# One more pair of column blocks in seven half products: the first third of the second FFNs of a two-layer hybrid trunk

## The chip, the cores and the metric

The kernel runs on one core of a Trainium2 chip. The metric is the device time of one execution in microseconds (us). Five engines work side by side, each through its own list of instructions in order: TensorE (PE) multiplies into PSUM banks of 512 float32 columns, VectorE (DVE) and ScalarE (ACT) read and write SBUF and PSUM, GpSimd (POOL) works in SBUF alone, and SyncE (SP) issues the weight loads. They meet only in semaphores.

## The reference, cut to what matters

Two layers. Each runs a half-step feed-forward network (FFN), a mixing block of four branches, and a second half-step FFN. The change touches the second FFN of each layer only.

```python
D_MODEL, SEQ, DEPTH, D_FF = 1024, 512, 2, 2816

def rms_norm(x, gain):
    xf = x * lax.rsqrt(jnp.mean(x * x, axis=-1, keepdims=True) + NORM_EPS)
    return xf * gain

def swiglu(x, w1, w3, w2):
    return (jax.nn.silu(x @ w1) * (x @ w3)) @ w2

for l in range(DEPTH):
    x = x + 0.5 * swiglu(rms_norm(x, ffn1_norm[l]), ffn1_w1[l], ffn1_w3[l], ffn1_w2[l])
    ...                                     # mixing block
    x = x + 0.5 * swiglu(rms_norm(x, ffn2_norm[l]), ffn2_w1[l], ffn2_w3[l], ffn2_w2[l])
```

## The kernel before, in words

**Tiling.** x, and the normalised input h, are kept transposed: 8 tiles of 128 model features by 512 tokens. The hidden width 2816 is 22 tiles of 128, taken in thirds of 8, 8 and 6. A *lot* is one 512 KB load of weights, 8 blocks of 128x128, that gives one output tile. Lots pass through a ring of four slots (`raw`, `w_hi`, `w_lo`); the outputs of lots go through banks 0 to 3 in turn. An *up pair* is two neighbouring lots: one of w1 and one of w3 for the same hidden tile, which silu and a product make into one tile of g. Each third is first J up pairs and then 8 down lots.

**Precision.** Every product is three matmuls: high part by high part, low by high, high by low. The high part is a rounding copy (`high`, L562, by ACT); the low part is the difference (`low_of`, L567, by DVE or POOL). So a plain lot (`gemm`, L651 to L655) is 8 blocks x 3 = 24 matmuls of 512 columns, and a plain pair 48.

**Seven half products.** A *halved* pair treats its two lots and the two halves of the tokens as a 2x2 product and computes it with 7 products of half size instead of 8, each 4 blocks x 3 = 12 matmuls of 256 columns (`half`, L700 to L704). It needs four sums of weights, T1, T3, T2, T4 (`add_t` by DVE into banks 5 and 7, L2421 to L2431; rounded by ACT in `round_t`, L1692, into `t_hi`; low parts by DVE in `low_t`, L2437, into `t_lo`), and four sums of h, made once per FFN (`sums_of_h`, L2454 to L2463; rounded in `round_s`, L1758). PE's order for the first halved pair is q1, q5, q6, q2, q7; from the second on it is q1, q3 of the pair before, q5, q6, q4 of the pair before, q2, q7. Three of these wait for other engines within the pair: q6 for `copy_x` (ACT, L1707), which copies q1's result to a second bank; q7 for `take_y` (DVE, L2512), which itself waits for q6 and for `copy_v` (ACT, L1712); and q1 for the low part of the pair's first lot, made by POOL in `lows_of_pair`.

**Start of the second FFN.** `PLAIN_PAIRS` gives, for each FFN, layer and third, how many pairs are plain. For the second FFN it is (3, 0, 0) in both layers: in the first third, pairs 0 to 2 are plain and pairs 3 to 7 halved. The lots of the first third are called n, n+1, ... here. Around the three plain pairs the order is written out by hand in `three_plain`, once for ACT and once for DVE. Rms-norm is applied late: h holds x times the gain, its sums of squares go through PE (`norm_sums`, behind lots n and n+1), ACT makes `rstd` by Ln and Exp (`rstd_of`), and `pair_of_plain` (L2502, L2504) multiplies by rstd as it evicts the banks of a plain pair. ACT then applies silu (L1717), DVE multiplies (`multiply`, L2468), and ACT rounds g (`round_g`, L1721). The table of ScalarE changes three times there: Ln, Exp, Silu.

**Loads.** SP loads a lot into its slot when the low part of the slot's last lot is made, and, if that lot was in a halved pair, also when that pair's T4 is summed (`lot_in`).

Of the kernel before, what the change touches and what calls it, by code (L numbers as in the profile page):

```python
# [31 lines left out]


HALF = SEQ // 2
PLAIN_PAIRS = (((6, 0, 6), (3, 0, 6)), ((3, 0, 0), (3, 0, 0)))
DOWN_HALVED = ((), (0, 1))
DOWN_ORDER = (0, 4, 1, 5, 2, 6, 3, 7)
DOWN_LEAD = 2
# [180 lines left out]
def trunk(nc, x_in, positions, w_lots, par_in, s5_in, con_in, gamma_in, out, s5_taps, s5_ud, s5_wd):  # L219
# [5 lines left out]
    with ctx:  # L225
# [196 lines left out]
        S = {}  # L422
# [23 lines left out]
        def slot(n):  # L446
            return (n + OUT.layer * NLOT) % 4

        def R(r):
            return 3 * OUT.layer + r  # L450
# [107 lines left out]
        def high(act, n, k0=0):  # L558
            s = slot(n)
            slot_used(act, n)  # L560
            raw_ready(act, n)
            act.activation(w_hi[:, s, k0:KT], raw[:, s, k0:KT], AFT.Copy).then_inc(S["hi_done"], 1)  # L562
# [1082 lines left out]
        def _(act):  # L1645
# [114 lines left out]
            def plain(n, i, g):  # L1760
# [3 lines left out]
                split_hi(act, n + 5)  # L1764
                round_g(i, g)

            def three_plain(n, g, which):

                whole = 0 in DOWN_HALVED[which]
                high_sum(2 * which)  # L1770
                round_s(which)
                high(act, n + 4)
                high(act, n + 5)
                rstd_of(2 * which)
                silu(n, 0, g)
                round_g(0, g, whole)
                high(act, n + 6)
                round_weights(n + 6)
                silu(n + 2, 1, g)
                round_g(1, g, whole)  # L1780
                silu(n + 4, 0, g)
# [95 lines left out]
            def ffn2():  # L1877
                g0 = G(1)
                for th, J in enumerate(THIRDS):
                    n, i0 = FIRST_LOT[1][th], PLAIN_PAIRS[1][OUT.layer][th]  # L1880
                    if th == 0:
                        three_plain(n, g0, 1)
                    halved(n, i0, J, g0, th in DOWN_HALVED[1])
                    n, g0 = n + 2 * J, g0 + J
                    if th in DOWN_HALVED[1]:
                        down_halved(1, th, n, g0)
                    elif OUT.layer < DEPTH - 1:
                        for j in range(KT):
                            split_hi(act, n + j + 4)
                            tile_of(3, j, (OUT[n + j], 0))  # L1890
                    else:
                        for j in range(4):
                            split_hi(act, n + j + 4)
# [445 lines left out]
        def _(dve):  # L2339
# [6 lines left out]
            V = dve  # L2346
# [12 lines left out]
            def low_sum(r):  # L2359
                V.wait_ge(S["sum_hi_done"], R(r))  # L2360
                V.tensor_tensor(sum_lo[:, :], sq_sum[:, :], sum_hi[:, :].bitcast(f32), SUB).then_inc(S["sum_lo_done"], 1)
# [87 lines left out]
            def sums_of_h(which):  # L2449
                V.wait_ge(S["x3_in_xcopy"], hn_at(which, KT - 1))  # L2450
                hn_of = hn if which else hn_first
                one, two = slice(0, HALF), slice(HALF, SEQ)
                a11, a12, a21, a22 = hn_of[0][:, :, one], hn_of[1][:, :, one], hn_of[0][:, :, two], hn_of[1][:, :, two]
                TT(sm[S1][:, :, :], a21, a22, SUB).then_inc(S["x7_in_t_sum"], 1)  # L2454
                TT(sm[S3][:, :, :], a11, a21, SUB).then_inc(S["x7_in_t_sum"], 1)
                V.wait_ge(S["x7_in_t_sum"], s_at(which, S1))
                TT(sm[S2][:, :, :], sm[S1][:, :, :], a11, SUB).then_inc(S["x7_in_t_sum"], 1)
                V.wait_ge(S["x7_in_t_sum"], s_at(which, S2))
                TT(sm[S4][:, :, :], a12, sm[S2][:, :, :], ADD).then_inc(S["x7_in_t_sum"], 1)
                V.wait_ge(S["x7_in_t_sum"], s_at(which, S4))  # L2460
                for j in S_SUMS:
                    V.wait_ge(S["x0_in_t_hi"], s_at(which, j))
                    TT(s_lo[j][:, :, :], sm[j][:, :, :], s_hi[j][:, :, :].bitcast(f32), SUB).then_inc(S["w0_in_t_lo"], 1)  # L2463
# [34 lines left out]
            def pair_of_plain(n, i):  # L2498

                ta, tb, q = OUT[n], OUT[n + 1], i % 2  # L2500
                wait_out(V, ta)
                TT(silu_a[:, q], bank[ta % 4][:, :], rstd[:, :], MUL).then_inc(S["free%d" % (ta % 4)], 1)  # L2502
                wait_out(V, tb)
                TT(gated[:, q], bank[tb % 4][:, :], rstd[:, :], MUL).then_inc(S["free%d" % (tb % 4)], 1)  # L2504
                wait_taken(V, tb)
# [93 lines left out]
            def plain(n, i, g):  # L2599
# [9 lines left out]
                split_lo(V, n + 5)  # L2609
                low_g(i, g)  # L2610

            def three_plain(n, g, which):

                whole = 0 in DOWN_HALVED[which]
                low_sum(2 * which)
                sums_of_h(which)
                V.wait_ge(S["lo_done"], LOT(n + 4))
                low_of(V, n + 4)
                low_of(V, n + 5)
                V.wait_ge(S["rstd_ready"], R(2 * which + 1))  # L2620
                pair_of_plain(n, 0)
                multiply(0, g, whole)
                if not whole:
                    low_g(0, g)
                weights_t(n + 6)
                pair_of_plain(n + 2, 1)
                multiply(1, g, whole)
                if not whole:
                    low_g(1, g)
                pair_of_plain(n + 4, 2)  # L2630
                multiply(2, g, whole)
# [151 lines left out]
            def ffn2():  # L2783
                g0 = G(1)
                for th, J in enumerate(THIRDS):
                    n, i0 = FIRST_LOT[1][th], PLAIN_PAIRS[1][OUT.layer][th]
                    if th == 0:
                        three_plain(n, g0, 1)
                    halved(n, i0, J, g0, th if th in DOWN_HALVED[1] else None)
                    n, g0 = n + 2 * J, g0 + J  # L2790
                    final = OUT.layer == DEPTH - 1 and th == len(THIRDS) - 1
                    if th in DOWN_HALVED[1]:
                        down_halved(1, th, n)
                        continue
                    for j in range(KT - 1 if final else KT):
                        down(n, j, 0)
                        split_lo(V, n + j + 4)
                        if not final:
                            tile_of(3, j)
                    if final:  # L2800
                        for part in range(2):
                            t, tok = OUT[n + KT - 1] + part, slice(HALF * part, HALF * (part + 1))
                            wait_out(V, t)
                            V.scalar_tensor_tensor(x[:, KT - 1, tok], bank[t % 4][:, 0:HALF], 0.5, x[:, KT - 1, tok],
                                                   MUL, ADD).then_inc(S["free%d" % (t % 4)], 1)
# [677 lines left out]
```

## Time and profile before

| | |
|---|---|
| median of 3 runs | 2742.47 us (2742.37 to 2743.11) |
| the profiled execution's own time | 2742.97 us |
| its span in the trace | 2741.2 us |
| PE busy | 2735.9 us, 16342 matmuls |
| DVE, ACT, POOL busy | 1927.5, 1374.6, 970.2 us |
| DMA queues | 285.19 MB, mean 104 GB/s |

Times of rows are microseconds from the start of the span. 1.8 us of the profiled time lie outside the span. A matmul's recorded length is longer than the spacing of two starts, since matmuls overlap; the pace is read from starts. Short overlaps are also seen on DVE and ACT, so there too a step is the distance of two starts. In the timeline each row is: start, length, engine, line, operation, output<-input, partitions x elements, count, and in brackets the idle time before it with what ended it.

### The profile page before, as it was taken

To read this page: it belongs to the slowest core of one execution; us is meant where nothing else is said; L and a number is where in the kernel's file an instruction comes from. 1 tells how busy PE (TensorE), PEld (TensorE's weight loads), DVE (VectorE), ACT (ScalarE), POOL (GpSimd) and SP (SyncE) were. 2 spreads that over 40 slices of the span, in tenths; PEclk is the share of its full clock that TensorE was granted. 3 is DMA by queue.
4 is the path that set the end of the run, shared out by engine and by line. 5 is a ranking of instruction groups with operands and counts; after the bars stand their busy time and mean duration, and the time that the engine had idled before them with its cause. 6 is when DMAs were issued, how large, how long until landed. Compare 5 with 4: busy or idle time off the path is not lost.

```text
span 2741.2 us, 42858 instructions
## 1 busy us (share of the span) xinstructions
PE 2735.9 (100%) x16342; PEld 2344.8 (86%) x16342; DVE 1927.5 (70%) x3192; ACT 1374.6 (50%) x2215; POOL 970.2 (35%) x482
## 2 busy tenths in 40 slices
PE   9999999999999999999999999999999999999999
PEld 8898888777788889999998988887777888899998
DVE  7686857885667447888785778578856674588885
ACT  6353444655355446455563534446553653454553
POOL 0134824433343442232121357244333434432331
PEclk9999999999999999999999999999999999999999
DMA  5333583222222223233332335732222222323322
GB/s 171 108 107 117 150 181 109 78 76 70 85 85 85 85 93 101 93 116 105 108 108 93 116 115 156 175 108 78 77 70 80 90 81 89 97 93 104 108 102 100
DMA packets 113262, 285.19 MB, mean 104 GB/s; under 512 B 35632, under 2 KB 45360, under 8 KB 112560
## 3 DMA queue, kind: packets, MB, share of 16 engines
q1 hardware_dynamic: 113072, 282.61, 33.2%
q8 instruction: 125, 2.05, 0.3%
q14 instruction: 65, 0.53, 0.1%
HBM read 268.93 MB, written 9.44 MB: 102 GB/s over the span
## 4 chain that ended last, share of the span: by engine, by line
PE 99%; DVE 0%; DMA 0%; ACT 0%; issue 0%; SPq 0%; ACTq 0%; DVEq 0%
PE bank L653 21%; PE bank L654 21%; PE bank L655 21%; PE bank L702 8%; PE bank L703 8%; PE bank L704 8%; PE bank L679 1%; PE bank L680 1%; PE bank L681 1%; PE bank L1117 1%; PE bank L1136 1%; PE bank L1151 1%; PE bank L886 1%; PE bank L1250 1%; PE bank L1104 0%; PE bank L1309 0%
## 5 line engine op out<-in xcount | busy, mean ns | idle before, releaser
L495 POOL TENSOR_TENSOR w_lo<-raw,w_hi 128x1024 fp32r<-128x1024 f32 x208 | 519.9, 2503 | 872.1 <-ACT w_hi L487 872.1
L653 PE MATMUL bank<-h_hi,w_hi 128*128 128x512 f32 x1504 | 593.3, 395 | 0.5 <-DVE silu_a L2502 0.3
L655 PE MATMUL bank<-h_hi,w_lo 128*128 128x512 f32 x1504 | 585.9, 390 | 0.0
L654 PE MATMUL bank<-h_lo,w_hi 128*128 128x512 f32 x1504 | 585.8, 390 | 0.0
L567 POOL TENSOR_TENSOR w_lo<-raw,w_hi 128x1024 fp32r<-128x1024 f32 (+1 forms) x138 | 253.0, 1854 | 765.7 <-DVE bank L2423 695.3
L487 ACT ACTIVATE w_hi<-raw 128x1024 fp32r<-128x1024 f32 x294 | 309.3, 1056 | 287.6 <-PE bank L655 249.6
L653 PEld LDWEIGHTS bank<-h_hi,w_hi 128*128 128x128 f32 x1504 | 282.3, 188 | 65.7 <-issue 7.1
L655 PEld LDWEIGHTS bank<-h_hi,w_lo 128*128 128x128 f32 x1504 | 282.3, 188 | 59.9
L654 PEld LDWEIGHTS bank<-h_lo,w_hi 128*128 128x128 f32 x1504 | 282.5, 188 | 56.4
L1692 ACT ACTIVATE t_hi<-bank 128x512 fp32r<-128x512 f32 x276 | 162.6, 599 | 207.1 <-DVE bank L2421 61.7
L653 PE MATMUL bank<-g_hi,w_hi 128*128 128x512 f32 x570 | 222.1, 390 | 0.0
L654 PE MATMUL bank<-g_lo,w_hi 128*128 128x512 f32 x570 | 221.9, 389 | 0.0
L655 PE MATMUL bank<-g_hi,w_lo 128*128 128x512 f32 x570 | 221.7, 389 | 0.0
L2437 DVE TENSOR_TENSOR t_lo<-bank,t_hi 128x512 fp32r<-128x512 f32 x276 | 189.7, 689 | 37.7 <-ACT t_hi L1692 26.6
L702 PE MATMUL bank<-s_hi,t_hi 128*128 128x256 f32 x732 | 206.7, 282 | 0.0
L704 PE MATMUL bank<-s_hi,t_lo 128*128 128x256 f32 x732 | 206.4, 282 | 0.0
L703 PE MATMUL bank<-s_lo,t_hi 128*128 128x256 f32 x732 | 206.4, 282 | 0.0
L562 ACT ACTIVATE w_hi<-raw 128x1024 fp32r<-128x1024 f32 (+1 forms) x184 | 163.1, 893 | 77.5 <-PE bank L704 61.0
L495 DVE TENSOR_TENSOR w_lo<-raw,w_hi 128x1024 fp32r<-128x1024 f32 x86 | 128.8, 1497 | 52.6 <-ACT w_hi L487 52.5
L702 PEld LDWEIGHTS bank<-s_hi,t_hi 128*128 128x128 f32 x732 | 140.5, 192 | 0.5 <-DVE bank L2512 0.5
L704 PEld LDWEIGHTS bank<-s_hi,t_lo 128*128 128x128 f32 x732 | 138.9, 190 | 0.0
L703 PEld LDWEIGHTS bank<-s_lo,t_hi 128*128 128x128 f32 x732 | 138.9, 190 | 0.0
(494 smaller groups left out, 6226.0 us busy)
## 6 DMA issues: line engine op xcount, KB each, us to landing
raw<-in_w_lots SPq DMA_DIRECT2D x478, 512.0 KB, 3.6
s_wd<-s_z SPq DMA_DIRECT2D x8, 512.0 KB, 2.7
s_t<-s_taps SPq DMA_DIRECT2D x16, 256.0 KB, 11.0
da_s<-da_qk SPq DMA_DIRECT2D x16, 256.0 KB, 4.1
x<-in_x SPq DMA_DIRECT2D x8, 256.0 KB, 5.5
raw_k<-in_w_lots SPq DMA_DIRECT2D x8, 256.0 KB, 5.8
s_w_im<-s_wd SPq DMA_DIRECT2D x32, 64.0 KB, 4.2
s_w_re<-s_wd SPq DMA_DIRECT2D x32, 64.0 KB, 3.0
```

The lines of the kernel that those rows point to most:

```text
L487: act.activation(w_hi[:, s], raw[:, s], AFT.Copy).then_inc(S["hi_done"], 1)
L495: eng.tensor_tensor(w_lo[:, s], raw[:, s], w_hi[:, s].bitcast(f32), SUB).then_inc(S["lo_done"], 1)
L562: act.activation(w_hi[:, s, k0:KT], raw[:, s, k0:KT], AFT.Copy).then_inc(S["hi_done"], 1)
L567: eng.tensor_tensor(w_lo[:, s, k0:KT], raw[:, s, k0:KT], w_hi[:, s, k0:KT].bitcast(f32), SUB).then_inc(S["lo_done"], 1)
L653: pe.matmul(b[:, :], w_hi[:, s, kw], xh[:, k], start=(k == 0), stop=False)
L654: pe.matmul(b[:, :], w_hi[:, s, kw], xl[:, k], start=False, stop=False)
L655: return pe.matmul(b[:, :], w_lo[:, s, kw], xh[:, k], start=False, stop=(k == nk - 1))
L702: pe.matmul(o, hi[:, k0 + k], x_hi[k], start=start and k == 0, stop=False, skip_group_check=True)
L703: pe.matmul(o, hi[:, k0 + k], x_lo[k], start=False, stop=False, skip_group_check=True)
L704: m = pe.matmul(o, lo[:, k0 + k], x_hi[k], start=False, stop=(k == 3), skip_group_check=True)
L1692: act.activation(t_hi[parity(n)][j][:, :, :], sums_bank(j), AFT.Copy).then_inc(S["x0_in_t_hi"], 1)
L2437: TT(t_lo[q][j][:, :, :], sums_bank(j), t_hi[q][j][:, :, :].bitcast(f32), SUB).then_inc(S["w0_in_t_lo"], 1)
```

## The change

The second FFN's first third gets 2 plain and 6 halved pairs in both layers, through a new order `two_plain` on ACT and on DVE. In it, T1 and T3 of pair 2 (lots n+4, n+5) are summed right behind the low parts of the sums of h, ahead of the eviction of lots n and n+1. The rest of the pair's weight sums stands between that eviction and the first `multiply`. PE, POOL and SP have no edited lines; they follow `PLAIN_PAIRS`.

```diff
-PLAIN_PAIRS = (((6, 0, 6), (3, 0, 6)), ((3, 0, 0), (3, 0, 0)))
+PLAIN_PAIRS = (((6, 0, 6), (3, 0, 6)), ((2, 0, 0), (2, 0, 0)))
...
+            def two_plain(n, g, which):
+
+                whole = 0 in DOWN_HALVED[which]
+                high_sum(2 * which)
+                round_s(which)
+                high(act, n + 4)
+                rstd_of(2 * which)
+                round_weights(n + 4)
+                silu(n, 0, g)
+                round_g(0, g, whole)
+                silu(n + 2, 1, g)
...
-                        three_plain(n, g0, 1)
+                        two_plain(n, g0, 1)
```

The lines above are ScalarE's; VectorE's are:

```diff
+            def two_plain(n, g, which):
+
+                whole = 0 in DOWN_HALVED[which]
+                low_sum(2 * which)
+                sums_of_h(which)
+                add_t(n + 4, T1)
+                add_t(n + 4, T3)
+                V.wait_ge(S["rstd_ready"], R(2 * which + 1))
+                pair_of_plain(n, 0)
+                low_t(n + 4, T1)
+                add_t(n + 4, T2)
+                low_t(n + 4, T3)
+                low_t(n + 4, T2)
+                add_t(n + 4, T4)
+                low_t(n + 4, T4)
+                multiply(0, g, whole)
+                if not whole:
+                    low_g(0, g)
+                pair_of_plain(n + 2, 1)
+                multiply(1, g, whole)
...
-                        three_plain(n, g0, 1)
+                        two_plain(n, g0, 1)
```

`round_weights(m)` on ACT is: round T1, round T3, `high(m + 1)` for the upper half of the lot, round T2, round T4. Behind `two_plain`, ACT goes on in `halved` with `high(n + 6)`, `copy_x(n + 4)`, `round_g(1)`, the roundings of T1 and T3 of pair 3, `high(n + 7)`, `copy_v(n + 4)`; DVE goes on with T1, T3 and the low part of T1 of pair 3, then `take_y(n + 4)`. In layer 0, POOL clears the semaphores of the mixing block behind the low parts of the first halved pair, after a wait for `round_g(0)`.

## Rows read from the trace of the kernel before

**Rows 1.** The page: busy time of the engines, and the granted clock in 40 slices.

```profile
PE 2735.9 (100%) x16342; PEld 2344.8 (86%) x16342; DVE 1927.5 (70%) x3192; ACT 1374.6 (50%) x2215; POOL 970.2 (35%) x482
...
PEclk9999999999999999999999999999999999999999
```

**Rows 2.** Waits of PE, whole run: who for whom, total us, times, longest.

```profile
PE bank L880 <- DVE roundc L3303: 1.1, 1, 1.1
```

**Rows 3.** Timeline of PE, layer 0: lot n+4, q1 of two pairs, q6, next q1.

```profile
1056.03 0.39 PE L653 MATMUL bank<-h_hi,w_hi 128*128 128x512 f32 x1
...
1066.91 0.28 PE L702 MATMUL bank<-h_hi,w_hi 128*128 128x256 f32 x1
...
1069.76 0.28 PE L702 MATMUL bank<-s_hi,t_hi 128*128 128x256 f32 x1
...
1074.03 0.28 PE L702 MATMUL bank<-h_hi,w_hi 128*128 128x256 f32 x1
...
1084.08 0.28 PE L702 MATMUL bank<-h_hi,w_hi 128*128 128x256 f32 x1
```

**Rows 4.** Timeline of DVE, layer 0, same stretch.

```profile
1049.31 2.35 DVE L567 TENSOR_TENSOR w_lo<-raw,w_hi 128x1024 fp32r<-128x1024 f32 x2
...
1053.04 0.69 DVE L2468 TENSOR_TENSOR g_whole<-gated,silu_a 128x512 f32<-128x512 f32 x1 [0.17 <-ACT silu_a L1717]
1053.64 0.69 DVE L2421 TENSOR_TENSOR bank<-raw 128x512 f32<-128x512 f32 x1
...
1055.86 0.69 DVE L2437 TENSOR_TENSOR t_lo<-bank,t_hi 128x512 fp32r<-128x512 f32 x1 [0.92 <-ACT t_hi L1692]
...
1060.53 0.68 DVE L2502 TENSOR_TENSOR silu_a<-bank,rstd 128x512 f32<-128x512 f32 x1
...
1067.11 0.69 DVE L2504 TENSOR_TENSOR gated<-bank,rstd 128x512 f32<-128x512 f32 x1 [3.84 <-PE bank L655]
1067.84 0.69 DVE L2468 TENSOR_TENSOR g_whole<-gated,silu_a 128x512 f32<-128x512 f32 x1
...
1071.47 0.43 DVE L2512 TENSOR_TENSOR bank<-v_sb,bank 128x256 f32<-128x256 f32 x1 [0.81 <-PE bank L704]
...
1081.78 0.42 DVE L2512 TENSOR_TENSOR bank<-v_sb,bank 128x256 f32<-128x256 f32 x1
...
1084.28 0.42 DVE L2516 TENSOR_TENSOR gated<-v_sb,bank 128x256 f32<-128x256 f32 x1 [0.99 <-PE bank L704]
```

**Rows 5.** Timeline of ACT, layer 0, same stretch.

```profile
1045.72 1.99 ACT L562 ACTIVATE w_hi<-raw 128x1024 fp32r<-128x1024 f32 x2
...
1052.30 0.64 ACT L1717 ACTIVATE silu_a<-silu_a 128x512 f32<-128x512 f32 x1 [0.76 <-DVE silu_a L2502]
...
1059.29 0.60 ACT L1692 ACTIVATE t_hi<-bank 128x512 fp32r<-128x512 f32 x1 [1.36 <-DVE bank L2431]
1061.24 0.63 ACT L1717 ACTIVATE silu_a<-silu_a 128x512 f32<-128x512 f32 x1 [1.35 <-DVE silu_a L2502]
...
1068.54 0.37 ACT L1707 ACTIVATE bank<-bank 128x256 f32<-128x256 f32 x1 [3.66 <-PE bank L704]
...
1070.82 0.39 ACT L1712 ACTIVATE v_sb<-bank 128x256 f32<-128x256 f32 x1
```

**Rows 6.** Timeline of ACT where Gelu follows copies, layer 0 mixing.

```profile
446.12 1.05 ACT L487 ACTIVATE w_hi<-raw 128x1024 fp32r<-128x1024 f32 x1
447.19 1.28 ACT L2059 ACT_TABLE_LOAD   x1
448.48 0.60 ACT L2059 ACTIVATE gel<-bank 128x512 f32<-128x512 f32 x1
```

**Rows 7.** The page, DMA issues: line, count, KB each, median us from issue to landing.

```profile
raw<-in_w_lots SPq DMA_DIRECT2D x478, 512.0 KB, 3.6
```

**Rows 8.** Timeline of POOL, layer 0: low parts of the second halved pair.

```profile
1069.82 3.67 POOL L567 TENSOR_TENSOR w_lo<-raw,w_hi 128x1024 fp32r<-128x1024 f32 x2 [10.64 <-DVE bank L2423]
```

**Rows 9.** Timeline of ACT, layer 1: the first `copy_x` of the second FFN.

```profile
2432.64 0.37 ACT L1707 ACTIVATE bank<-bank 128x256 f32<-128x256 f32 x1 [3.65 <-PE bank L704]
```

## The prediction

> **What bounds the kernel now.** I read the page first, for the busy shares and the clock, then the waits of TensorE, then the timelines of all engines at the start of the second FFN. PE is busy for 2735.9 of 2741.2 us at the full granted clock, and no other engine is above 71% [rows 1]. The longest wait of PE in the whole run is 1.1 us, at the very start [rows 2]; at the start of the second FFN it has none. So the kernel ends when PE's list ends. A change can win only by the matmul time that it removes, and loses every microsecond by which another engine comes late for PE. Both have to be read from the one place that changes; I take layer 0, and lots n, n+1, ... count from its first third.
>
> **What is removed.** A plain pair is 48 matmuls of 512 columns: from the start of lot n+4 at 1056.03 to the first half product at 1066.91, 10.88 us [rows 3]. A halved pair is 84 matmuls of 256 columns: from one q1 to the next, 1074.03 to 1084.08, 10.05 us [rows 3]. A half product is a seventh, 1.436 us. One pair converted in each layer gives 0.83 us, 1.66 us in both. It is not the eighth that the arithmetic drops, because the short matmuls run at 10.05/84 = 0.120 us for 256 columns and the long ones at 10.88/48 = 0.227 us for 512: more than half. This is the most that the change can give, 0.06% of the run.
>
> **What has to be ready earlier.** The first q1 moves from 1066.91 to 1056.03; lots n to n+3 stay where they are. The first halved pair is then pair 2, and its q6 is due two products behind q1, as now (1066.91 to 1069.76, 2.85 us) [rows 3], at 1058.88. q6 needs `copy_x` on ACT, which in the new order stands behind the weight sums, both silus, one rounding of g and one `high`. In the kernel before, ACT sat idle for 3.66 us ahead of that copy [rows 5], so nothing there was late. Now I follow the two lists, step by step; a step is the distance of two starts.
>
> 1. DVE comes free of the low parts of h's sums at 1049.31 [rows 4]. A 128x512 operation behind another takes 0.60 (1053.04 to 1053.64) [rows 4]. T1 starts at 1049.31, T3 at 1049.91, the evictions of n and n+1 at 1050.51 and 1051.11. rstd must be there by 1050.51: ACT makes two `high` from 1045.72 in 1.99 [rows 5], now one, and Ln, a table load of 1.28 [rows 6] and Exp, each taken like a silu's 0.64 [rows 5], end near 1049.3. Not late.
> 2. Behind the second eviction the next operation starts 0.73 later (1067.11 to 1067.84) [rows 4]: low part of T1 at 1051.84. From there to ACT's rounding of T4 both engines work in turns, and the same sequence took 1055.86 to 1059.29, 3.43 us [rows 4, 5]. T4 is rounded at 1055.27, and DVE is free at 1051.84 + 4.67 = 1056.51 (1055.86 to 1060.53) [rows 4].
> 3. Now silu. Exp was the last function, so a table load is due, and I have to say where. Before, it stood behind Exp and was covered by the wait for DVE. The rows of Gelu show a load directly ahead of the function that needs it, behind a copy that needed none [rows 6]. So I put it behind the rounding of T4: 1055.27 + 0.60 + 0.03, then 1.28, silu at 1057.19. Here it covers nothing, and DVE waits for it.
> 4. `multiply` starts 0.74 behind silu (1052.30 to 1053.04) [rows 4, 5]: 1057.93. The eviction of n+2 follows at 1058.53, the second silu 0.71 behind it (1060.53 to 1061.24) [rows 4, 5]: 1059.24. The first rounding of g fits in between.
> 5. `high(n+6)`: a silu is 0.63 long and ACT overlaps two instructions by some 0.1 (2 x 1.05 against 1.99) [rows 5, 6], so 1059.8; `copy_x` 0.95 later, 1060.75, its length 0.37 [rows 5], and 0.1 to hand over (silu ends at 1052.94, DVE starts at 1053.04). q6 starts at 1061.2 instead of 1058.88: PE waits 2.3 us.
>
> **What is late next.** `copy_v` starts 2.28 behind `copy_x` (1068.54 to 1070.82) [rows 5], at 1063.03; with 0.39 and the hand-over `take_y` starts at 1063.5 and is done at 1064.0; q7 is due at 1061.2 + 2.85 = 1064.05. Level, cost 0. The next `take_y` comes 10.31 later (1071.47 to 1081.78) [rows 4], done at 1074.3. q1 of pair 3 is at 1061.2 + 4.27 = 1065.5 (1069.76 to 1074.03) [rows 3], its q7 six products later at 1074.1. PE waits 0.2. Then DVE has 0.99 us in hand (the idle time ahead of 1084.28) [rows 4], and the lag is gone.
>
> **Edits with one answer.** POOL's low parts of the first halved pair: T3 is there at 1050.6, the two take 3.67 [rows 8], done at 1054.4 for q1 at 1056.03; cover 1.6 us. SP: the load of n+8 now waits for T4 of pair 2, near 1055.2; it lands within 3.6 [rows 7] and is first read behind pair 3's sums, near 1069. The conversion gives each halved pair behind it nothing new to do, and the swap of the two buffers of T (parity) moves no wait. The added pair gives DVE eight operations of 0.60 for T and takes two low parts (2.35 together) and whole evictions from it [rows 4]; outside the first 15 us this lies beside PE, since DVE still waits for PE in the steady pairs (0.99 us) [rows 4].
>
> **The sum.** Per layer -0.83 + 2.3 + 0.2 = +1.7 us. Layer 1 has the same timing: its first `copy_x` had 3.65 us of idle time ahead of it against 3.66 [rows 5, 9]. Together +3.4 us. Against the profiled execution, 2742.97, that is 2746.4; that execution is 0.5 us above the median of the runs, so I take 2745.9. The unknowns: the place of the load, worth 1.29 per layer; hand-overs and overlaps, some 0.3 per layer either way; a second round of lag in pair 4, 0 to 0.4 per layer. So 2744.3 to 2747.9 for this case.
>
> The Trainium skill (ScalarE: Activation LUTs, What ACT_TABLE_LOAD costs) adds a drain of about 1.38 us to each switch of tables. In the rows Gelu starts 0.01 us behind the end of the load [rows 6], so I do not count it. Counted, it would add 2.8 us over both layers: 2748.7.
>
> **The rivals.** *The load lies elsewhere or is covered* (behind Exp, as now). Then silu starts right behind T4's rounding, at 1055.9, and DVE, free at 1056.5, is the later one; all from step 4 on comes 1.29 earlier, and q6 at 1059.95 waits 1.1. Per layer -0.83 + 1.1 = +0.3: 2743.0. For it: nothing in the rows of Gelu, but there the copies before it were of another kind. Chance 0.10.
> *No wait at all*, because the chain is shorter than I make it: -1.66, 2740.8. It would have to be 2.3 us shorter, of 11.4. Chance 0.05.
> *POOL is late in layer 0* (the slower side). POOL clears the mixing block's semaphores behind the first halved pair, now after `round_g(0)`, which ends near 1059.3, and only then makes the low parts of pair 3. Its first is 1024 columns of the 1536, some 2.45 of the 3.67 us, and q1 of pair 3 is due at 1065.5. The trace shows no time for the clearing: it lies in 10.64 us of idle [rows 8], so it costs 0 to 10.6. From 3.8 us on PE waits, up to 6.9 us in layer 0: up to 2752.8. I take 0, since idle of that size is what a wait for T3 leaves. Chance 0.08.
> *The granted clock falls* to its lower level, 1.2 GHz, behind the new 2.3 us wait. The trace has full clock throughout, also behind the 1.1 us wait [rows 1, 2], so nothing shows it; if the 4.3 us from q6 to the next q1 ran at half pace, +4.3 per layer, 2754.5. Chance 0.04. The Trainium skill (TensorE: Matmul & The Clock Gate, HAM oscillation) says that idle gaps of PE between bursts can bring the lower level back; no run here shows it yet.
>
> **How the numbers follow.** The forecast has a chance of 0.70, the covered load 0.10, no wait 0.05, POOL 0.08, the clock 0.04; 0.03 is for what I do not see. A measurement of this kernel can tell about 0.2%, 5.5 us, from no change. The first three cases lie within it, but for a tail of the forecast where the chain is longer by over 1 us per layer (0.05). So same 0.79, slower 0.18, faster 0.03. The range: from the case without a wait, 2740.7, to 2748.4, the long end of the forecast with a little of POOL's.
>
> **What would show it.** Right: among the waits of PE in both second FFNs one of some 2.3 us at q6 (t_hi, s_hi, L702) for ACT's copy L1707, and a table load between T4's rounding and silu. 16342 + 2 x (84 - 48) = 16414 matmuls. From lot n to the second halved q1 the stretch is longer by the wait. Wrong: the load behind Exp and a wait near 1.1; no wait at q6; a wait at pair 3's q1 for POOL's w_lo; a clock below 1.00 in a slice around 1061 or 2425.

## The result: 4.9 us longer, and the profile after

| | before | after |
|---|---|---|
| median (20 runs each) | 2742.63 us (2742.04 to 2743.45) | 2747.53 us (2745.69 to 2748.35) |
| the profiled execution's own time | 2742.97 us | 2747.94 us |
| its span | 2741.2 us | 2745.9 us |
| lot n to first down lot, layer 0 | 83.20 us | 86.12 us |
| the same, layer 1 | 83.20 us | 84.84 us |

The ratio of the times is 1.0017, 95% interval [1.001, 1.0023]. The median lies inside the prediction's range, and the ratio below the 0.2% that it set as no change; the forecast was +3.4 us, the medians say +4.9. The 20 runs fall into two groups: 8 at 2745.69 to 2746.75 with a mean granted clock of 1.000, and 12 at 2747.15 to 2748.35 with 0.999. The profiled execution is of the second group. All 20 runs of the kernel before have 1.000; of 97 more that were taken beside the experiments none has 0.999, one has 0.949 (2746.41 us) and one, slow throughout and not compared, 0.929 (5324.7 us).

The page after, for [rows 1]:

```profile
PE 2735.7 (100%) x16414; PEld 2347.6 (85%) x16414; DVE 1931.6 (70%) x3212; ACT 1379.4 (50%) x2227; POOL 977.9 (36%) x486
...
PEclk9999999999999999999999999999999999999999
```

There are 72 matmuls more, as worked out, and they should take 1.66 us less, yet PE's busy time falls by only 0.2: for a while they run at a lower clock. Forty slices of 69 us are too coarse to show that; it needs a window of its own, below.

Waits of PE after, whole run, for [rows 2]; the columns are who for whom, us in total, times, the longest:

```profile
PE bank L702 <- ACT bank L1707: 4.0, 2, 2.0
PE bank L886 <- ACT w_hi_k L2340: 1.4, 1, 1.4
PE bank L880 <- DVE roundc L3336: 1.1, 1, 1.1
```

The first row is new: q6 waits for `copy_x`, once in each layer. The other two lie at the start of the run. That start varies from kernel to kernel: the wait at L886 is 0.6 before and between 0 and 1.4 in the kernels run here, and lot n of layer 0 starts between 1032.94 and 1034.08. In after it is at 1033.90, 0.12 later than before, and so is everything behind it that doesn't wait. So starts of two kernels are compared below by their distance from lot n.

Timeline of ACT after, layer 0, for [rows 5]:

```profile
1055.36 0.60 ACT L1692 ACTIVATE t_hi<-bank 128x512 fp32r<-128x512 f32 x1 [1.36 <-DVE bank L2443]
1055.98 1.28 ACT L1717 ACT_TABLE_LOAD   x1
1057.27 0.63 ACT L1717 ACTIVATE silu_a<-silu_a 128x512 f32<-128x512 f32 x1
...
1059.27 0.63 ACT L1717 ACTIVATE silu_a<-silu_a 128x512 f32<-128x512 f32 x1
1059.80 1.04 ACT L562 ACTIVATE w_hi<-raw 128x1024 fp32r<-128x1024 f32 x1
1060.75 0.36 ACT L1707 ACTIVATE bank<-bank 128x256 f32<-128x256 f32 x1
...
1063.05 0.38 ACT L1712 ACTIVATE v_sb<-bank 128x256 f32<-128x256 f32 x1
```

The table load stands between T4's rounding and silu. Timeline of DVE after, same stretch, for [rows 4]: DVE waits 1.25 us for the silu behind that load, and everything up to `copy_x` stands behind this.

```profile
1049.43 0.69 DVE L2433 TENSOR_TENSOR bank<-raw 128x512 f32<-128x512 f32 x1
...
1057.94 0.69 DVE L2480 TENSOR_TENSOR g_whole<-gated,silu_a 128x512 f32<-128x512 f32 x1 [1.25 <-ACT silu_a L1717]
...
1063.51 0.43 DVE L2524 TENSOR_TENSOR bank<-v_sb,bank 128x256 f32<-128x256 f32 x1 [0.64 <-ACT v_sb L1712]
```

Timeline of PE after, for [rows 3]: lot n, q1, the last matmul of q5 and the first of q6, then the start of q2, and the first down lot; behind them q6 in layer 1.

```profile
1033.90 0.39 PE L653 MATMUL bank<-h_hi,w_hi 128*128 128x512 f32 x1
...
1056.15 0.28 PE L702 MATMUL bank<-h_hi,w_hi 128*128 128x256 f32 x1
...
1058.88 0.28 PE L704 MATMUL bank<-s_hi,t_lo 128*128 128x256 f32 x1
1061.16 0.39 PE L702 MATMUL bank<-s_hi,t_hi 128*128 128x256 f32 x1 [2.01 <-ACT bank L1707]
...
1062.90 0.41 PE L702 MATMUL bank<-h_hi,w_hi 128*128 128x256 f32 x1
1063.12 0.41 PE L703 MATMUL bank<-h_lo,w_hi 128*128 128x256 f32 x1
...
1120.02 0.40 PE L653 MATMUL bank<-g_hi,w_hi 128*128 128x512 f32 x1
...
2428.22 0.39 PE L702 MATMUL bank<-s_hi,t_hi 128*128 128x256 f32 x1 [1.98 <-ACT bank L1707]
```

q6 starts at 1061.16. From 1062.90 two matmuls stand 0.22 us apart instead of 0.12. Windows of PE show why (columns: window, length, busy and count, granted clock, DMA share, GB/s):

```profile
1056.20:1058.80 2.60, 2.60 (x24) 1.00 0.92 304
...
1062.40:1063.40 1.00, 1.00 (x7) 0.50 0.00 0
1063.50:1065.40 1.90, 1.90 (x11) 0.50 0.00 0
1066.00:1075.00 9.00, 9.00 (x78) 1.00 0.37 120
2428.50:2433.00 4.50, 4.50 (x40) 1.00 0.02 4
```

1.1 us behind the wait the granted clock goes to its lower level, 1.2 GHz, and some 3.4 us later it is back (1062.3 to 1065.7). In layer 1 the same wait has no such stretch.

**Where the time went.** The measure from here on is the length from the start of lot n to the first down lot, which needs no guess at the cause. Before it was 83.20 in both layers, from these rows of PE's timeline of before:

```profile
1033.78 0.39 PE L653 MATMUL bank<-h_hi,w_hi 128*128 128x512 f32 x1
...
1116.98 0.40 PE L653 MATMUL bank<-g_hi,w_hi 128*128 128x512 f32 x1
```

After, layer 1 is undisturbed: 84.84, +1.64 for a forecast of +1.7. Layer 0 is 86.12, +2.92: the same 1.64, and 1.28 for the lower clock. Together 4.56. The span grew by 4.7; 0.12 of the rest is the later start of lot n in layer 0. The time grew by 4.97, as the part outside the span is 2.0 us instead of 1.8.

### The profile page after: what moved, and what is told of

Its sections match the earlier page's. It is cut to its first block, busy times and chain, and to the rows that moved or that the text cites. A ratio compares the mean times of both kernels' runs of the same rounds, so it can differ in the third digit from the quotient of the medians.

```text
span 2745.9 us, 43064 instructions
## 1 busy us (share of the span) xinstructions
PE 2735.7 (100%) x16414; PEld 2347.6 (85%) x16414; DVE 1931.6 (70%) x3212; ACT 1379.4 (50%) x2227; POOL 977.9 (36%) x486
## 4 chain that ended last, share of the span: by engine, by line
PE 97%; DVE 1%; ACT 1%; issue 0%; DMA 0%; SPq 0%; ACTq 0%; DVEq 0%
PE bank L653 20%; PE bank L655 20%; PE bank L654 20%; PE bank L702 9%; PE bank L703 9%; PE bank L704 9%; PE bank L679 1%; PE bank L681 1%; PE bank L680 1%; PE bank L1117 1%; PE bank L1136 1%; PE bank L1151 1%; PE bank L886 1%; PE bank L1250 1%; DVE s_lo L2475 0%
## 5 line engine op out<-in xcount | busy, mean ns | idle before, releaser
L653 PE MATMUL bank<-h_hi,w_hi 128*128 128x512 f32 x1472 | 580.9, 395 | 0.5 <-DVE silu_a L2514 0.3
L655 PE MATMUL bank<-h_hi,w_lo 128*128 128x512 f32 x1472 | 573.4, 390 | 0.0
L654 PE MATMUL bank<-h_lo,w_hi 128*128 128x512 f32 x1472 | 573.3, 389 | 0.0
L567 POOL TENSOR_TENSOR w_lo<-raw,w_hi 128x1024 fp32r<-128x1024 f32 (+1 forms) x142 | 260.3, 1855 | 763.3 <-DVE bank L2435 728.8
L653 PEld LDWEIGHTS bank<-h_hi,w_hi 128*128 128x128 f32 x1472 | 276.3, 188 | 64.3 <-issue 7.1
L655 PEld LDWEIGHTS bank<-h_hi,w_lo 128*128 128x128 f32 x1472 | 276.3, 188 | 58.6
L654 PEld LDWEIGHTS bank<-h_lo,w_hi 128*128 128x128 f32 x1472 | 276.5, 188 | 55.3
L702 PE MATMUL bank<-s_hi,t_hi 128*128 128x256 f32 x756 | 214.0, 283 | 4.0 <-ACT bank L1707 4.0
L704 PE MATMUL bank<-s_hi,t_lo 128*128 128x256 f32 x756 | 213.3, 282 | 0.0
L703 PE MATMUL bank<-s_lo,t_hi 128*128 128x256 f32 x756 | 213.3, 282 | 0.0
```

Source lines behind the costliest of these rows:

```text
L567: eng.tensor_tensor(w_lo[:, s, k0:KT], raw[:, s, k0:KT], w_hi[:, s, k0:KT].bitcast(f32), SUB).then_inc(S["lo_done"], 1)
L653: pe.matmul(b[:, :], w_hi[:, s, kw], xh[:, k], start=(k == 0), stop=False)
L654: pe.matmul(b[:, :], w_hi[:, s, kw], xl[:, k], start=False, stop=False)
L655: return pe.matmul(b[:, :], w_lo[:, s, kw], xh[:, k], start=False, stop=(k == nk - 1))
L702: pe.matmul(o, hi[:, k0 + k], x_hi[k], start=start and k == 0, stop=False, skip_group_check=True)
L703: pe.matmul(o, hi[:, k0 + k], x_lo[k], start=False, stop=False, skip_group_check=True)
```

## The experiments

The theory: a chain ACT - DVE - ACT of fixed length, with silu's table load in it, decides when `copy_x` comes; PE loses what it comes late, and no more; the lower clock is a second cost, set off by the wait. Rivals: the wait only uncovers another one behind it; the loss comes of the conversion itself (POOL, the loads, the shorter matmuls); the lower clock comes with the conversion or by chance. All stage lengths below are from lot n to the first down lot, layer 0 / layer 1; before is 83.20 / 83.20.

### Experiment 1: silu ahead of T4's rounding

```diff
                 round_s(which)
                 high(act, n + 4)
                 rstd_of(2 * which)
-                round_weights(n + 4)
+                round_t(n + 4, T1)
+                round_t(n + 4, T3)
+                high(act, n + 5, 4)
                 silu(n, 0, g)
+                round_t(n + 4, T2)
+                round_t(n + 4, T4)
```

> Only ScalarE's order in two_plain is changed: the first silu, with its table load, stands behind high(n+5) and ahead of the rounding of T2, where ScalarE sat idle for 1.5 us. Theory (the chain through the table load sets q6, and a wait of PE of 2.0 us or more can bring the granted clock down): T4's rounding comes some 0.3 us later, silu is no longer in the chain, q6's wait falls from 2.0 to 0.9 to 1.2 us per layer; -1.0 per layer against the changed kernel's undisturbed time of 2746.2, and no clock fall: 2744.2, every run within 1.5 us of the others, granted clock 1.00 around 1061. Rival (the part above the forecast, 4.9 against 3.4, has nothing to do with the wait's length, it comes from the longer program or its loads): 2745.5, and a spread of 2.5 us as in the changed kernel.

Measured: 2744.08 us (2743.82 to 2747.0, 11 runs), ratio 1.0006 [0.9997, 1.0015]. Stages 83.88 / 83.79. Of experiment 1, the waits of PE and then ACT's timeline:

```profile
PE bank L702 <- ACT bank L1707: 1.9, 2, 1.0
```

```profile
1051.41 1.28 ACT L1717 ACT_TABLE_LOAD   x1
1052.71 0.63 ACT L1717 ACTIVATE silu_a<-silu_a 128x512 f32<-128x512 f32 x1
...
1055.19 0.60 ACT L1692 ACTIVATE t_hi<-bank 128x512 fp32r<-128x512 f32 x1 [1.36 <-DVE bank L2447]
...
1059.23 0.36 ACT L1707 ACTIVATE bank<-bank 128x256 f32<-128x256 f32 x1
```

The load now lies in the time in which ACT waits for DVE anyway. Lot n starts at 1033.42 here and at 1033.90 in after. Counted from it, T4's rounding comes 0.31 us later than in after, as expected, `copy_x` comes 1.04 earlier, and the wait halves. So the place of silu with its load was worth 1.0 us in each layer (83.79 against 84.84 in layer 1). The load was not moved without silu. But in after silu without the load would have been done when DVE came free (an estimate from its rows: 1055.98 + 0.63 + 0.1 to hand over, against 1057.94 - 1.25 = 1056.69), so the load alone makes DVE's wait of 1.25 us; here that wait is gone, and 0.31 of it is paid back at T4. 10 of 11 runs have a clock of 1.000; one, at 2747.0, has 0.999.

### Experiment 2: only the copy earlier

```diff
                 round_g(0, g, whole)
+                copy_x(n + 4)
                 silu(n + 2, 1, g)
```

(The copy's later place, behind `high(n + 6)`, drops out.)

> copy_x of the first halved pair stands ahead of the second silu and of high(n+6); nothing else is changed. Theory: q6's wait falls from 2.0 to some 0.5 us, but copy_v and take_y stay where they are (1063.5), so q7 now waits some 1.4 us: the same loss, in two parts. Undisturbed time as the changed kernel's, 2746.1. If a long single wait is what brings the clock down, no run shows it and the upper group (2747.1 to 2748.4) is gone; if the summed idle time counts, the upper group stays, median 2747.5. Rival for the chain (q6 is the only late one): -2.0 per layer, 2742.2.

Measured: 2746.70 us (2746.34 to 2746.89, 11 runs), ratio 1.0014 [1.0005, 1.0023]. Stages 85.05 / 84.95. Waits of PE in experiment 2:

```profile
PE bank L702 <- DVE bank L2527: 2.8, 2, 1.4
...
PE bank L702 <- ACT bank L1707: 0.9, 2, 0.5
```

q6 waits 1.5 us less, and q7, two products on, 1.4 us for `take_y`. The stage is even 0.11 longer in layer 1 than without the edit. This is why a wait at the head of a chain can't be bought off alone: what stands behind it (`high`, two roundings, `copy_v`, `take_y`) is as late as ever. It also bears on the clock: the loss is the same, but in two pieces, and in none of 11 runs is the mean clock under 1.000.

### Experiment 3: everything that stands behind the chain earlier

```diff
                 silu(n, 0, g)
+                round_t(n + 4, T2)
+                round_t(n + 4, T4)
+                high(act, n + 6)
                 round_g(0, g, whole)
+                copy_x(n + 4)
                 silu(n + 2, 1, g)
+                copy_v(n + 4)
```

(With experiment 1's edit; the later places of the moved steps drop out.)

> ScalarE alone: silu early as in e1_silu_early, high(n+6) in the idle time behind T4's rounding, copy_x behind round_g(0), copy_v behind the second silu. Theory: q6 due at 1059.0 and q7 due at 1061.9 are both met, PE waits nowhere in the first third; what is left is the saving of 0.83 us per layer: 2741.0, 1.7 us below the kernel before. Rival (the conversion costs something else, in the steady pairs or at the third's end): 2742.5 or more, with waits of PE outside the first halved pair.

Measured: 2742.81 us (2742.42 to 2743.29, 11 runs), ratio 1.0 [0.9991, 1.0009]. Stages 83.15 / 83.05: the loss is gone, but of the 0.83 that each conversion saves only 0.05 and 0.15 arrive. In layer 0 q7 of the first halved pair is still 0.48 late and that of the next 0.25, both for DVE, which makes other steps ahead of `take_y`. The expected 2741.0 was missed: the expectation had not followed DVE's list as far as these two steps.

### Experiment 4: layer 0 alone

```diff
-PLAIN_PAIRS = (((6, 0, 6), (3, 0, 6)), ((2, 0, 0), (2, 0, 0)))
+PLAIN_PAIRS = (((6, 0, 6), (3, 0, 6)), ((2, 0, 0), (3, 0, 0)))
```

(Layer 1 keeps `three_plain` on both engines.)

> The change in layer 0 alone; layer 1 keeps three plain pairs. Theory: half of the undisturbed loss, +1.8 us, and the clock fall in part of the runs, +1.5 us: two groups, near 2744.4 and 2745.9. Rival (POOL's clearing of semaphores, which layer 0 alone has, costs time): more than half of the loss, 2745.5 or more also in the undisturbed runs.

Measured: 2745.04 us (2744.31 to 2745.89, 11 runs), ratio 1.0009 [1.0, 1.0018]. Stages 86.20 / 83.31, with one wait of 2.0. Four of 11 runs have a clock of 0.999 (2745.37 to 2745.89); the seven with 1.000 go from 2744.31 to 2745.57, with a mean 2.1 above before. That is near one layer's 1.64, and below the 2745.5 of the rival. Against a cost of POOL's clearing of semaphores, which only layer 0 has, speaks more that in after the waits of the two layers are alike (2.01 and 1.98), and that POOL's second step starts in after as soon as its sum is there:

```profile
1050.85 3.66 POOL L567 TENSOR_TENSOR w_lo<-raw,w_hi 128x1024 fp32r<-128x1024 f32 x2 [13.21 <-DVE bank L2435]
1061.98 3.64 POOL L567 TENSOR_TENSOR w_lo<-raw,w_hi 128x1024 fp32r<-128x1024 f32 x2 [7.47 <-DVE bank L2435]
```

### Experiment 5: experiment 3 with DVE's steps for q7 first

```diff
+                    if i0 == 2 and i == i0:
+                        take_y(a, i)
...
+                        if i0 == 2 and i == 3:
+                            take_y(a, i)
```

(The first stands ahead of the low part of T1 of pair 3, the second ahead of the next pair's sum T4.)

> e3_all_early with two more moves on VectorE: take_y of the first halved pair ahead of the low part of T1, and take_y of the second ahead of its T4 sum. e3's trace gives its first third 83.15 us against 83.20 before, with q7 of the first pair 0.5 us late and q7 of the second 0.25 late: together they eat the saving. Theory (the saving of 0.83 us per layer is real and is only covered by late q7s): both stretches fall to 82.4 us, no wait of PE for VectorE there, median 2741.3, 1.4 below before. Rival (a fixed cost of the sixth halved pair that is not a wait): the stretch stays at 83.1 and the median at 2742.7.

Measured: 2742.25 us (2741.68 to 2742.62, 11 runs), ratio 0.9998 [0.9989, 1.0007]. Stages 82.85 / 82.79. Half of the saving arrives (0.35 and 0.41 of 0.83; expected were stages of 82.4). What is left is q1 of pair 3, 0.43 late in layer 0, for POOL:

```profile
PE bank L702 <- POOL w_lo L567: 0.2, 1, 0.2
```

### Experiment 6: the change with a longer wait

Four small chained copies of ACT ahead of `copy_x`.

```diff
+                    if i0 == 2 and i == i0:
+                        for _ in range(4):
+                            chain(act.activation(warm, epsc, AFT.Copy))
```

> The changed kernel with four small chained copies on ScalarE ahead of copy_x, which add about 1 us to q6's wait: 3.0 us in place of 2.0. Theory (the fall of the clock follows from the wait's length): +1.0 per layer from the wait itself, and the fall to 1.2 GHz now in nearly every run and in both layers, each 1.3 to 1.6 us: median near 2751. Rival (the fall has to do with where in time the wait lies, not with its length): it comes in about half of the runs as before, in one layer at most: 2748.2 and 2749.8, median 2749.

Measured: 2749.52 us (2749.09 to 2750.59, 9 runs), ratio 1.0026 [1.0016, 1.0036]; the waits are 2.9 us each. Stages 88.23 / 85.74. All 9 runs have a mean clock of 0.999. Windows of PE in experiment 6, in the wait and behind it, then the whole stretch in layer 1 from a second answer:

```profile
1059.20:1061.50 2.30, 0.00 (x0) 0.87 0.00 0
1061.75:1062.75 1.00, 1.00 (x4) 0.50 0.00 0
...
1068.00:1069.00 1.00, 1.00 (x11) 1.00 0.19 37
```

```profile
2423.00:2440.00 17.00, 14.09 (x110) 1.00 0.34 119
```

In layer 0 the clock has fallen before PE works again, and the stage pays 2.49 more than layer 1's, where it never falls. So the longer wait brings the lower clock in every run, as the theory said, but in the profiled one in a single layer, which it did not; the median lies between theory and rival. A wait of 0.9 us more costs 0.90 in the undisturbed layer (85.74 against 84.84).

### Experiments 7 and 9: the kernel before, with a wait of its own

Here nothing is converted; chained copies delay the first `copy_x` of the three-plain order.

```diff
+                    if n >= MIX0 and i0 == 3 and i == i0:
+                        for _ in range(22):
+                            chain(act.activation(warm, epsc, AFT.Copy))
```

> The kernel before, three plain pairs, with 22 small chained copies on ScalarE ahead of the first copy_x of the second FFNs, which had 3.66 us of idle time there; it makes a wait of PE of 1.5 to 3 us at q6 without the conversion. Theory: the loss is the wait plus about 0.3 us of refill per layer, and in part of the runs 1.3 to 1.6 us per fall of the clock, as in the changed kernel: 2747 to 2750, spread over 1.5 us. Rival (the fall belongs to the converted pair's own work): no run with a lower granted clock, spread below 1 us.

Measured with 22 copies: 2744.25 us (2743.76 to 2744.82, 11 runs), ratio 1.0006 [0.9997, 1.0015]. The recorded waits are 0.4 us, far less than was meant, and the stages 84.12 / 84.12. All 11 runs have 1.000, so this says only that waits of 0.4 us leave the clock alone; the longer waits that the expectation asked for were not there. With 30 copies:

> As e7_before_wait, with 30 small chained copies in place of 22: those made a wait of 0.4 us only, so eight more of 0.2 make it 2.0, as in the changed kernel, but with three plain pairs and no conversion. Theory: each layer loses what the changed kernel loses, without the saving of 0.83: 2.5 us, so 2747.5 undisturbed; and part of the runs show a granted clock of 0.999 and 1.3 us more per fall. Rival (the fall belongs to the converted pair's own work): clock 1.000 in all runs, spread below 1 us.

Measured: 2749.48 us (2749.23 to 2751.04, 8 runs), ratio 1.0026 [1.0015, 1.0036]. Stages 86.00 / 87.25, waits of 2.3 each, and a mean clock of 0.999 in all 8 runs. Windows of PE in experiment 9, layer 1:

```profile
2438.80:2440.00 1.20, 1.20 (x8) 0.54 0.07 14
2440.00:2441.00 1.00, 1.00 (x7) 0.50 0.00 0
2441.00:2442.00 1.00, 1.00 (x6) 0.50 0.00 0
2442.00:2443.00 1.00, 1.00 (x10) 0.85 0.00 0
```

The row of 1.20 us shows it set in behind the wait, and the last row shows it end. So the lower clock needs no conversion: a wait of this size in the kernel before brings it too, at 1.25 us (87.25 against 86.00).

### Experiment 8: the first weight sums behind the evictions

```diff
                 sums_of_h(which)
-                add_t(n + 4, T1)
-                add_t(n + 4, T3)
                 V.wait_ge(S["rstd_ready"], R(2 * which + 1))
                 pair_of_plain(n, 0)
+                add_t(n + 4, T1)
+                add_t(n + 4, T3)
```

> The changed kernel with T1 and T3 summed behind the eviction of n and n+1, not ahead of it; this undoes the order that the change's name speaks of. Theory (low part of T1 waits for ScalarE's rounding, which comes 1.2 us later but was 1.2 us early): the chain to copy_x is at most 0.2 us longer, POOL's low part is ready at 1054.6 for q1 at 1056.1; per layer +0.1 to +0.2: median within 0.5 of the changed kernel's, 2747.8. Rival (the order carries 1.2 us per layer, two operations of 0.60): 2750.

Measured: 2748.02 us (2746.63 to 2749.32, 11 runs), ratio 1.002 [1.0011, 1.0029]. The waits are 2.2 us, the stages 85.08 / 86.31, with the lower clock now in layer 1. Undisturbed that is 0.24 us per layer more than the change's own order (85.08 against 84.84). So this detail of the change is worth a quarter of a microsecond in an undisturbed layer, not the 1.2 of the rival; it doesn't touch the table load. 10 of 11 runs have 0.999.

### Experiment 10: GpSimd's part earlier still

```diff
-                        lows_of_pair(n)
+                        lows_of_pair(n, early=which == 1 and th == 0 and i == 3)
```

(On experiment 5. POOL makes the low part of lot n+6 before it waits for the sum T3 of pair 3.)

> e5_takes_early, with GpSimd making the low part of lot n+6 as soon as its high part is there, no longer behind the T3 sum: e5's trace has one wait left in the first third, at q1 of the second halved pair for that low part, 0.44 us late with its refill. Theory: the stretch from lot n to the first down lot falls from 82.8 to 82.4 in both layers, the full saving of 0.83, and the median to 2741.5, some 1.1 below the kernel before. Rival (GpSimd's earlier operation slows VectorE or ScalarE, or another wait takes its place): the stretch stays at 82.8 and the median at 2742.2.

Measured: 2744.24 us (2743.53 to 2745.04, 11 runs), ratio 1.0006 [0.9997, 1.0015]. Stages 84.64 / 82.98, where 82.4 were expected: in layer 0 a new wait of 1.6 us, at q7 for `take_y`. Timeline of DVE in experiment 10, layer 0 and (last row) layer 1, then of ACT and of POOL in layer 0:

```profile
1056.87 0.68 DVE L2491 TENSOR_TENSOR g_whole<-gated,silu_a 128x512 f32<-128x512 f32 x1
...
1059.14 2.83 DVE L2491 TENSOR_TENSOR g_whole<-gated,silu_a 128x512 f32<-128x512 f32 x1 [0.39 <-ACT silu_a L1717]
...
2424.61 1.24 DVE L2491 TENSOR_TENSOR g_whole<-gated,silu_a 128x512 f32<-128x512 f32 x1 [0.39 <-ACT silu_a L1717]
```

```profile
1057.59 0.63 ACT L1721 ACTIVATE g_hi<-g_whole 128x512 fp32r<-128x512 f32 x1 [0.41 <-DVE g_whole L2491]
```

```profile
1059.01 2.40 POOL L567 TENSOR_TENSOR w_lo<-raw,w_hi 128x1024 fp32r<-128x1024 f32 x1 [4.53 <-ACT g_hi L1721]
```

The second `multiply`, 0.68 us when POOL rests, takes 2.83 when a POOL step has started 0.13 before it, and ends 0.56 behind that step's end (1061.41 to 1061.97), as if it had only then begun. DVE steps with one operand in PSUM keep their length beside POOL: in after, the four that start from 1050.63 to 1052.67 take 0.68 to 0.70 us, beside POOL's step from 1050.85. `multiply` reads both inputs from SBUF. The Trainium skill (SBUF — State Buffer, SBUF: two separate sides) says that GpSimd and a VectorE operation with two SBUF inputs share a port pair that is locked for a whole instruction; the trace agrees. In layer 1, where POOL has no clearing ahead of this step, the step runs from 2422.73 to 2425.30 and the same `multiply` takes 1.24.

These rows also bound what the prediction could not see in before, the length of POOL's clearing in layer 0: `round_g(0)` ends at 1058.22 and POOL's next step starts at 1059.01, so it takes at most 0.8 us, against the 3.8 for which the prediction had cover.

### Experiment 11: the order arranged around that

```diff
+                high(act, n + 6)
                 round_t(n + 4, T4)
-                round_g(0, g, whole)
-                copy_x(n + 4)
                 silu(n + 2, 1, g)
+                copy_x(n + 4)
+                round_g(0, g, whole)
                 copy_v(n + 4)
...
-                multiply(0, g, whole)
                 pair_of_plain(n + 2, 1)
+                multiply(0, g, whole)
                 multiply(1, g, whole)
```

(On experiment 10. The first part is ScalarE's, with `high` between the roundings of T2 and T4, the second VectorE's, where the call of `low_g`, which is not run in this FFN, drops out as well; POOL's clearing of semaphores moves one pair on.)

> The version of e10 (all of e5, GpSimd's low part of half product q6 early) with the orders moved so that no VectorE instruction with both inputs in SBUF lies beside a GpSimd step: VectorE evicts T3 and the next column block ahead of the two multiplies, GpSimd's low part comes beside PSUM-reading VectorE steps, its clearing of semaphores one pair later; ScalarE makes the high part of the sum h between the two roundings of the low parts. Theory: the three multiplies and sums take their 0.6 to 0.7 us again (2.83 in e10), no wait of TensorE stays in the two layers, each stage from lot n to the first down lot is 0.83 shorter than before (82.37), and the time is 2742.6 - 1.7 + 0.35 = 2741.3. Rival: another wait takes the place of the one removed (the first half product of pair 3 for GpSimd, 0.2 in e5, or a multiply blocked again), stages of 82.8 or more and 2742.2 or above.

Measured: 2741.57 us (2740.85 to 2742.64, 11 runs), before in the same runs 2742.57; ratio 0.9997 [0.9988, 1.0006]. The waits of PE in experiment 11 are all at the start of the run. Then DVE's and POOL's timeline:

```profile
PE bank L880 <- DVE roundc L3351: 1.1, 1, 1.1
PE bank L886 <- ACT w_hi_k L2351: 0.3, 1, 0.3
PE bank L653 <- DVE silu_a L2525: 0.3, 1, 0.3
```

```profile
1057.26 1.29 DVE L2491 TENSOR_TENSOR g_whole<-gated,silu_a 128x512 f32<-128x512 f32 x2
...
1059.75 0.43 DVE L2535 TENSOR_TENSOR bank<-v_sb,bank 128x256 f32<-128x256 f32 x1
```

```profile
1054.37 2.40 POOL L567 TENSOR_TENSOR w_lo<-raw,w_hi 128x1024 fp32r<-128x1024 f32 x1 [0.80 <-ACT w_hi L562]
```

Stages 82.41 / 82.41, 0.79 shorter in each layer than before: nearly the whole 0.83. POOL's step ends at 1056.77, and the two multiplies behind it take 0.65 each. This version has a median 1.0 us under before, and 6.0 under after. The interval can't tell it from before; that the conversion now saves time shows only in the stage lengths, which the start of the run doesn't touch. Expected was 2741.3.

## Why the prediction was right, and where it was not

**The saving**, 0.83 per layer: right. Experiment 11, without a wait, has 0.79 in both layers, and the matmuls are the 16414 of the forecast.

**Steps 1 to 5**, the chain. Each start as forecast and as it came in layer 0:

| | forecast | trace |
|---|---|---|
| sum T1, DVE | 1049.31 | 1049.43 |
| low part of T1, DVE | 1051.84 | 1051.94 |
| rounding of T4, ACT | 1055.27 | 1055.36 |
| silu, behind its table load | 1057.19 | 1057.27 |
| first `multiply` | 1057.93 | 1057.94 |
| `copy_x` | 1060.75 | 1060.75 |
| q6, PE | 1061.2 | 1061.16 |
| `copy_v` | 1063.03 | 1063.05 |
| `take_y` | 1063.5 | 1063.51 |

The choice that carried the sum was step 3, the place of the table load, read from the rows of Gelu; experiment 1 shows its worth. The drain of the Trainium skill (ScalarE: Activation LUTs, What ACT_TABLE_LOAD costs), which the prediction did not count, isn't there: the load starts 0.02 us behind the end of the copy ahead of it, and silu 0.01 behind the load.

**The wait at q6**: right, with two small misses that cancel. q6 was forecast 2.32 us late and is 2.16 late. But the first matmuls behind a wait are spaced wider than the rest, which the prediction did not count, and q2 is 2.28 late.

**What is late next**: right. q7 was put as level and the next one 0.2 late; in layer 1 q6 costs 2.28 and the q7 of the second pair 0.20 with the step ahead of it, and 2.28 + 0.20 - 0.83 = 1.65. Experiments 2 and 3 show how thin that level is: the next lateness stands right behind.

**POOL, the edits with one answer**: right (the waits of after, experiment 4, and the 0.8 us of experiment 10). **The sum**: 3.3 us in the stages against 3.4. The 8 runs at full clock have a mean of 2746.25, 3.6 over before. The forecast took the part outside the span as unchanged, and it is 0.2 longer; 0.12 more is the later start of the stage in the profiled run, which the edit did not aim at.

**What was weighed wrongly** is the last rival, *the granted clock falls*. It got a chance of 0.04, since the trace of before has full clock behind a wait of 1.1 us [rows 2]; but that row says nothing of a wait twice as long. In fact it comes on top in 12 of 20 runs, and the median is one of them. The price was mis-sized the other way: +4.3 in each layer, for both layers at half pace up to the next q1. In the profiled run the lower clock comes in one layer and lasts 3.4 us. In it the starts stand 0.21 us apart instead of 0.12, which makes 1.44; 0.16 of that come back, since the second pair's q7 is then no longer late. So it is +1.28. The means of the two groups lie 1.6 us apart, which fits one such stretch in each run of the upper one. The miss, 2747.53 against 2745.9, is within 0.1 this term and the 0.3 above. The rule cited there (TensorE: Matmul & The Clock Gate, HAM oscillation), that idle gaps bring the lower level back, is borne out by the run, with a gap of 2.0 us.

## What to carry to other kernels

Where PE is busy all the time, price an edit by following the two or three engines that hand work to each other step by step, as distances of starts; that gave each start to 0.12 us. Look in this chain for a table load: in experiment 1 it lies where its engine waits anyway and costs nothing, in after DVE waits nearly its whole length for it (1.25 of 1.28 us), and moving silu moved it. A late chain has to be shortened at all its consumers, or the wait moves to the next (experiments 2, 3, 5). And here a new wait of PE of some 2 us had a second price beside its length, the clock, in a part of the runs.

## What the runs showed of the hardware

**The clock behind one wait.** Recorded length of the longest wait in the stage, and the runs with a mean clock under 1.000:

| kernel | longest wait, us | runs at 0.999 |
|---|---|---|
| experiments 3, 5, 7, 11 | 0.0 to 0.4 | 0 of 44 |
| experiment 1 | 1.0 | 1 of 11 |
| experiment 2 | 1.4 | 0 of 11 |
| experiment 10 | 1.6 | 0 of 11 |
| experiment 4 (one such wait, the others have two) | 2.0 | 4 of 11 |
| after | 2.0 | 12 of 20 |
| experiment 8 | 2.2 | 10 of 11 |
| experiment 9 | 2.3 | 8 of 8 |
| experiment 6 | 2.9 | 9 of 9 |

The clock is printed to three places: a stretch of 3.4 us at half speed is 0.0006 of the run and just reads 0.999, so one shorter than some 2.7 us (an estimate from this) would read 1.000. The table counts only the longer ones.

Between the layers of one run the lower level costs 1.23 to 1.28 us in after, 8 and 9, and 2.49 in experiment 6's profile, where it sets in during the wait; in experiment 4, whose layer 1 has no such wait, it is 1.36 against layer 1 of after. In all five profiles that show it, it comes in one of the layers, though both have a wait of the same length in four of them. The times of experiments 6, 8 and 9 also fall into groups some 1.2 us apart (9: five at 2749.23 to 2749.50, three at 2750.74 to 2751.04), so some runs may pay it twice, or longer; only one of each was profiled. Why it comes in one layer only, and why the same wait brings it in one run and not in the next, stays open; no experiment here tells it.

**A wait costs more than its record.** In after the record says 2.01, the start of q6 is 2.16 late, and the first spacing behind it is 0.23 instead of 0.12. So this wait costs some 0.25 us more than the list of waits says. In experiment 7 a stage with a recorded wait of 0.43 is 0.92 longer: 0.27 of the rest is at the wait itself, and the other part at the next pair's q7, 0.16 late with no wait on record.

**VectorE beside GpSimd**: 2.83 us for a 0.68 us operation with two SBUF inputs (experiment 10), and none of it with an operand in PSUM; experiment 11 took the two apart and the delay was gone. It was to be seen in before already. At the very start of the stage POOL makes a low part from 1035.12 to 1037.52, and beside it DVE's `h_lo`, which reads two tiles in SBUF and takes 0.74 alone, takes 2.38 and ends at 1038.07, again 0.55 behind POOL's end:

```profile
1035.69 2.38 DVE L2366 SCALAR_TENSOR_TENSOR h_lo<-x,par,h_hi 128x512 fp32r<-128x512 f32 x1 [1.01 <-ACT h_hi L1658]
```
